# First mixer of a three-block kernel: the taps of two convolution blocks, and one gate block, in another place

**Profiler page.** How to read it: one execution, slowest core, us unless ns; L and a number is a source line. 1 busy time by engine, 2 the same in 40 slices (tenths; PEclk the granted TensorE clock), 3 DMA queues, 4 the chain that set the end, 5 groups by cost and what they waited for, 6 DMA issues and landing times.

```text
span 2472.0 us, 31838 instructions
## 1 busy us (share of the span) xinstructions
PE 2440.2 (99%) x13197; PEld 1984.0 (80%) x13197; DVE 1210.5 (49%) x2008; ACT 864.2 (35%) x1357; POOL 1078.7 (44%) x502
## 2 busy tenths in 40 slices
PE   9989989999999999999999999999999999999999
PEld 7778878888888877888888888888766678888887
DVE  7867657654343886554434632215465544322212
ACT  4444444122223415122223232223566742222221
POOL 4434435544444453644444554443322234544443
PEclk9999999999999999999999999999999999999999
DMA  4212213554443221554432233232211122232232
GB/s 161 69 60 74 81 60 111 172 176 163 157 133 99 90 92 54 187 174 159 146 101 94 88 104 101 95 102 77 78 60 52 61 76 95 86 102 94 94 102 85
DMA packets 72287, 257.43 MB, mean 104 GB/s; under 512 B 8144, under 2 KB 8656, under 8 KB 72144
## 3 DMA queue, kind: packets, MB, share of 16 engines
q1 hardware_dynamic: 60768, 216.21, 26.9%
q10 hardware_dynamic: 11376, 39.20, 4.4%
HBM read 253.28 MB, written 2.10 MB: 103 GB/s over the span
## 4 chain that ended last, share of the span: by engine, by line
PE 92%; DVE 6%; ACT 1%; issue 0%; DMA 0%; ACTq 0%; DVEq 0%
PE ps L528 28%; PE ps L530 27%; PE ps L529 27%; PE ps L790 2%; PE ps L597 1%; DVE tmpm L1494 1%; PE ps L578 1%; PE ps L546 1%; PE ps L958 1%; DVE arena L1494 1%; PE ps L891 1%; PE ps L948 1%; PE ps L699 0%; PE ps L554 0%; DVE XL L1503 0%; PE ps L937 0%
## 5 line engine op out<-in xcount | busy, mean ns | idle before, releaser
L2290 POOL TENSOR_TENSOR WL<-raw,WH 128x1024 fp32r<-128x1024 f32 x400 | 972.0, 2432 | 1154.1 <-ACT WH L998 1146.0
L528 PE MATMUL ps<-XH,WH 128*128 128x512 f32 x3144 | 1234.5, 393 | 10.3 <-DVE arena L1494 5.1
L529 PE MATMUL ps<-XL,WH 128*128 128x512 f32 x3144 | 1225.2, 390 | 0.0
L530 PE MATMUL ps<-XH,WL 128*128 128x512 f32 x3144 | 1224.9, 390 | 0.0
L528 PEld LDWEIGHTS ps<-XH,WH 128*128 128x128 f32 x3144 | 591.1, 188 | 143.3 <-issue 7.3
L530 PEld LDWEIGHTS ps<-XH,WL 128*128 128x128 f32 x3144 | 591.2, 188 | 124.0
L529 PEld LDWEIGHTS ps<-XL,WH 128*128 128x128 f32 x3144 | 591.5, 188 | 123.3 <-issue 2.2
L998 ACT ACTIVATE WH<-raw 128x1024 fp32r<-128x1024 f32 x302 | 318.3, 1057 | 720.7 <-PE ps L530 593.0
L1494 DVE SCALAR_TENSOR_TENSOR arena<-arena,ps 128x512 f32<-128x512 f32 x88 | 60.4, 687 | 507.7 <-ACT arena L1207 498.1
L2288 POOL CAST WH<-raw 128x1024 fp32r<-128x1024 f32 x98 | 107.4, 1096 | 217.7 <-PE ps L530 174.9
L1494 DVE SCALAR_TENSOR_TENSOR h<-ps,der,h 128x512 f32<-128x512 f32 (+1 forms) x106 | 77.7, 740 | 176.7 <-PE ps L530 176.7
(11 more groups left out here) (282 smaller groups left out, 1738.9 us busy)
## 6 DMA issues: line engine op xcount, KB each, us to landing
raw<-in_w SPq DMA_DIRECT2D x403, 512.0 KB, 3.4
arena<-in_w_mod ACTq DMA_DIRECT2D x72, 512.0 KB, 4.2
o_out<-h SPq DMA_DIRECT2D x8, 256.0 KB, 2.0
h<-in_x SPq DMA_DIRECT2D x7, 256.0 KB, 6.2
raw<-in_w SPq DMA_DIRECT2D x2, 256.0 KB, 3.9
arena<-in_c ACTq DMA_DIRECT2D x1, 512.0 KB, 4.7
vec<-in_vec SPq DMA_DIRECT2D x1, 295.5 KB, 5.7
h<-in_x ACTq DMA_DIRECT2D x1, 256.0 KB, 3.9
```

The lines of the kernel that those rows point to most:

```text
L528: e.matmul(b, wh, XH[:, x, :], start=i == 0, stop=False)
L529: e.matmul(b, wh, XL[:, x, :], start=False, stop=False)
L530: p = e.matmul(b, wl, XH[:, x, :], start=False, stop=i == len(slots) - 1)
L2290: e.tensor_tensor(lo, x, hi.bitcast(F32), SUB).then_inc(*did(("split", c)))
```

**Starting point.**

| | us |
|---|---|
| median of 3 runs | 2471.66 |
| lowest, highest | 2470.65, 2473.01 |
| the profiled execution | 2473.86 |
| its span (first to last instruction) | 2472.0 |
| PE busy | 2440.2 (99%) |
| DVE busy | 1210.5 (49%) |
| ACT busy | 864.2 (35%) |
| POOL busy | 1078.7 (44%) |
| mean granted clock of TensorE | 0.995 |

**Computes.**

```python
def mamba2_mixer(u, w_in, conv_w, conv_b, dt_bias, a_log, d_skip, gate_norm, w_out):
    z, xbc, dt = jnp.split(u @ w_in, [D_INNER, D_INNER + CONV_DIM], axis=-1)
    xbc = jax.nn.silu(causal_depthwise_conv(xbc, conv_w, conv_b))      # 4 taps
    xs, bm, cm = jnp.split(xbc, [D_INNER, D_INNER + N_GROUPS * D_STATE], axis=-1)
    dt = jax.nn.softplus(dt + dt_bias)
    y = ssd_chunked(xs * dt[..., None], dt * -jnp.exp(a_log), bm, cm)   # 32 heads of 64, 4 chunks of 128
    y = y + xs * d_skip[:, None]
    y = gated_group_rmsnorm(y, z, gate_norm)                            # 4 groups of 512
    return y @ w_out
```

**Modification.** Two tiles, 18 (b2) and 21 (c1), are now formed by PE in an x step, in the place of their former plain step. DVE's factor and ACT's first product come there too; the three taps, the tanh and the gate come with the plain step, which stands later: c1 behind D0 instead of ahead of it, b2 behind I0 instead of ahead of H0. In group 3, z30 stands ahead of C3 instead of behind it.

```diff
 FIRST = (16, 20, 0, 1, 2, 3)
+FACTOR_FIRST = FIRST + (18, 21)
...
 MAMBA = """
-xb0 xc0 b0 xu00 c0 dt0 xu01 u00 z00 A0 xu02 u01 z01 dec0 xu03 u02 z02 u03 B0 z03 b1 C0 c1 D0
-u10 E00 u11 E01 u12 E02 u13 E03 F0 A1 b2 H0 B1 I0
+xb0 xc0 b0 xu00 c0 dt0 xu01 u00 z00 A0 xu02 u01 z01 dec0 xu03 u02 z02 u03 B0 z03 b1 C0 xc1 D0 c1
+u10 E00 u11 E01 u12 E02 u13 E03 F0 A1 xb2 H0 B1 I0 b2
 C1 z10 z11 D1 z12 z13 E10 o00 c2 E11 o01 u20 E12 o02 u21 E13 o03 F1 u22 A2 H1 o04 o05 u23 B2 b3 I1 o06 o07
 z20 C2 z21 D2 z22 z23 E20 o10 c3 E21 o11 u30 E22 o12 u31 E23 o13 F2 u32 A3 H2 o14 o15 u33 B3 I2
-C3 z30 z31 D3 o16 z32 E30 z33 E31 o17 o20 E32 o21 o22 E33 F3 o23 H3 o24 o25 I3 o26 o27
+z30 C3 z31 D3 o16 z32 E30 z33 E31 o17 o20 E32 o21 o22 E33 F3 o23 H3 o24 o25 I3 o26 o27
 """
...
                 for what, g, i in mamba_order():
                     par = g % 2
-                    if what in ("u", "b", "c"):
+                    if what in ("xu", "xb", "xc"):
                         m = conv_tile((what, g, i))
                         if m not in FIRST:
                             linear([("u", m)], [tile(m)], X8, raw_x, ANY)
+                    elif what in ("u", "b", "c"):
+                        m = conv_tile((what, g, i))
+                        if m not in FACTOR_FIRST:
+                            linear([("u", m)], [tile(m)], X8, raw_x, ANY)
...
                     elif what in ("u", "b", "c"):
                         m = conv_tile((what, g, i))
-                        if m not in FIRST:
+                        if m not in FACTOR_FIRST:
                             round_weights("u", m)
                             conv(m, done)
...
                 def conv(m, n):
                     x, acc = ps("u", m), tmp[n % 2]
-                    if m not in FIRST:
+                    if m not in FACTOR_FIRST:
                         factor(m)
```

**Effect.** New time over old: 0.9976, so close to no change.

The changed kernel takes 2466.84 us by the median of 9 runs (2464.80 to 2469.01); the kernel before, beside it on the same chip, 2473.26 us (9 runs, 2470.65 to 2475.44). The ratio is 0.9976, 95% interval 0.9966 to 0.9986: 5.9 us faster, by 3.5 to 8.4. In a second set of runs it was 0.9975 (0.9967 to 0.9984; 11 runs of it, 27 of the kernel before).

The account below looks back on a forecast made before the run. PE, busy for 99% of the span, was taken as the bound. Gains of 0.8, 2.0 and 5.8 us gave -8.6, plus 1.65 for the clock -6.95: from 2471.66 to 2464.7 us, range 2461.0 to 2469.0.

Parts of the forecast that it names:

- Part 1: Group 0, c1's taps behind D0: D0's first product meets POOL's weight split; cost 1.25 us at b2.
- E00: PE's E step at group 0's first heads, waiting 1.65 us for DVE before; forecast to start at 96.3, not 96.82.
- E01: PE's E step in group 0, forecast to have a new wait in place of E00's.
- Rival D: At D0, no collision with POOL's split in part 1: -8.2, 2463.5 us; chance 0.05.
- Part 2: Group 0, b2's taps behind I0: spread waits 2.0 us instead of 5.0, z10 waits for its bank; gain 0.8 us.
- Part 3: At z13, the bank rotation gives it a bank freed earlier, so it starts when z12 ends: gain 2.0 us.
- E10: PE's E step in group 1, behind z13; the forecast gave no time for it.
- Rivals C and F: C: parts 2 and 3 bring nothing, 2467.5 us, chance 0.08; F: b2's tanh still ahead of the root, counted as C.
- Part 4: Group 3, z30 ahead of C3: C3's wait goes, z31 waits 2.0 us, z32 keeps 3 us; gain 5.8 us.
- The clock: New stalls ahead of z10, z31 and z32: one low stretch of TensorE's clock taken, costing 1.65 us.
- Rival A: At z10, z31 and z32, no new stall lowers the clock: -8.6, 2463.1 us; chance 0.32.
- Rival B: At z10, z31 and z32, all three new stalls lower the clock: -3.65, 2468.0 us; chance 0.12.
- Rival E: Groups 1 to 3, E steps get banks that DVE frees last: slower by 6.25, 2477.9 us; chance 0.05.
- E11: PE's E step in group 1, first of the range where waits were named as a sign of a wrong forecast.
- E33: PE's E step in group 3, last of the range where waits were named as a sign of a wrong forecast.

Follow-up runs that it names:

- the run with the norm products first: Kernel of b2 and the swap, with the four norm products ahead of their low parts in every I step: 2465.21 us, ratio 0.9963.
- b2 and the swap: Changed kernel with c1's move undone, b2's move and the z30/C3 swap kept: 2463.92 us, ratio 0.9962; again 2465.30 us, 0.9969.
- the run with 20 matmuls: Kernel before, with 20 matmuls of 128 columns put into each of its two long stalls (I0's spread, C3's states): 2472.79 us, ratio 1.0005.
- the last kernel: The run with the norm products first, plus DVE's gate for z31 ahead of D3's two heads: 2460.14 us, ratio 0.9950.

**Why the forecast came out as it did.**

The forecast was 2464.7 us in 2461.0 to 2469.0; it took 2466.84. Of the 2.1 us between, 1.6 are the kernel before, 2473.26 us in these runs where the forecast stood on 2471.66. Against the kernel before beside it the gain is 5.9 us by the ratio and 6.4 by the medians, where 6.95 were forecast.

- **Part 1, c1 behind D0: held.** L1765 ran 2.08 us from 89.45 (forecast: near 2.1, from 89.6), E00 came at 96.25 (96.3), and E01 had the new wait. The cost at I0 was 1.2 to 1.3 us in two pairs of profiles (1.25). Rival D, no collision, is out.
- **Part 2, b2 behind I0: held.** The table load came at 133.02 (133.09), the spread at 134.85 (134.91) with a wait of 2.01, z10 at 141.07 (141.1) behind a wait for the spread's bank. That wait was 1.23 us and not some 2.4 (141.1 - 138.7), since the clock fell behind the 2.01 us left at I0, which the forecast did not list among the new stalls; z10's bank hid it. z11 had no wait. That this was the bank, and no want of work done, is shown by the run with the norm products first: z10's wait went, and tile 18's bank then held z11 for 0.35 us, which was the next limit named.
- **Part 3, z13: held.** No wait in any kernel with b2's part, 2.03 us in each without it. E10 is 3.1 us earlier than before. Rivals C and F are out.
- **Part 4, the swap: held in its steps.** z31 waits 2.05 (2.0), D3 doesn't wait, z32 waits 2.91 (3). C3's tokens were ready 1.75 us ahead of D3 where the forecast had 0.1, but 1.6 of that is the low stretch that held D3 back; at full clock they would have been as close as forecast.
- **The clock: the term that was mis-sized.** To z32 the sum came out: 7.07 us from D0, against -8.6 + 1.65 = -6.95, with one paid low stretch, behind z31. That it would be one was a choice between rows that went both ways, not something worked out, so this agreement is in part luck. The forecast let z32's stall of 2.91 us go free, since it had been free at 350.37, and reckoned with one low stretch; the profiled execution has two, and the second costs 1.6 of the 2.4 us lost between z32 and the end (to the next stall 926.29 - 343.19 = 583.10 us, before 931.88 - 350.37 = 581.51). The remaining 0.8 lies in the later stage: 1.6 more between its two stalls (15.58 us as against 14.00) and 0.8 less behind them, by where low stretches fell in either execution. Rival A, in which no new stall lowers the clock, is out. Rival B has all three new stalls lower it; here those at z31 and z32 did, z10's 1.23 us did not, so B is closest in mechanism, though its time (2468.0) is not closer than the forecast's against the kernel before. The runs lie between: those with a mean clock of 0.998 took 2464.8 to 2466.8 us, those with 0.996 or 0.997 took 2465.3 to 2469.0.
- **Rival E, slower by late banks in the E steps: out.** No wait stands at E11 to E33.

What was wrong in the reasoning on the clock was to price each stall by one row of a stall of like length. The same kernel showed z32's stall with and without the slow clock (b2 and the swap, 2.91 and 2.90 us), and z13's 2.03 us, free in the kernel before, lowered the clock in the run with 20 matmuls.

The three parts' ratios alone (+0.07%, -0.10%, -0.08%) sum to -0.11%, the whole gives -0.24%. Each has an interval of some 0.09% either way, so the difference is not clear of noise. In the profiles the sum from D0 to z32 is +0.8 - 5.2 - 3.6 = -8.0 against -7.1. Behind z32 b2's part and the swap each pay for a low stretch there by themselves, and together they pay for it once.

**What to carry to other kernels.**

When a step is moved to shorten a wait for data, follow the PSUM banks in the order in which they are let go: here two of the three long waits gave way to one for a bank, and two reorderings on DVE, which add no work, took the waits for these banks from 6.7 to 1.6 us and the stretch from D0 to z32 from 254.8 to 249.0. Count the stalls that remain, and not only those removed, before booking a gain in clock: here the clock fell behind stalls of 2.0 us in some executions and stayed up behind 2.9 us in others, so one profile doesn't price a stall. Test a change's parts one by one: one of the three was a loss of 1.2 to 1.5 us in the whole.

**What the runs showed of the hardware.**

- A stall of 2.0 us was enough for the clock to fall to 0.50 (at 327.95 and 134.85 of the changed kernel, and at 159.66 of the kernel with 20 matmuls), yet one of 2.03 us and one of 2.90 us didn't lower it. (The Trainium skill, "TensorE: Matmul & The Clock Gate", section "Why this matters for your kernels", warns of gaps over about 3 us; here the measurement decides: shorter ones count.)
- A low stretch that is paid costs about 1.6 us in these profiles (7.17 and 7.21 us from z31 to D3 where 5.6 is the time at full clock: 331.26 - 325.65 in the last kernel; 583.10 us from z32 to the next stall where it was 581.51).
- Of two DVE instructions of one line, the one with a PSUM input ran at 0.69 us beside POOL's split and the one with two SBUF inputs at 1.38 (2.08 and 2.53 us in the kernels in which that line has two SBUF inputs both times).
